# Gate and gain rows spread by DRAM transfers instead of matmuls, the boundary between two layers done one token tile at a time, and bias slabs loaded earlier

**Profiler page.** The page is one execution under the profiler, slowest core; times in us unless marked ns, Lnnn a source line. Parts: engine busy times, 40 slices in busy tenths (PEclk is TensorE's granted clock), DMA queues, the critical chain, the costliest instruction groups (busy, mean ns, idle before and its releaser), DMA issues.

```text
span 2242.2 us, 32987 instructions
## 1 busy us (share of the span) xinstructions
PE 2148.4 (96%) x13650; PEld 1801.0 (80%) x13650; DVE 1486.7 (66%) x1914; ACT 962.2 (43%) x1353; POOL 201.0 (9%) x385
## 2 busy tenths in 40 slices
PE   5979999999889999999999999999999989999997
PEld 3768878887878878876888888787777989988876
DVE  0445879876655888865796666667776878445654
ACT  2324555554334554555632222223446444444443
POOL 2201111100011111100010100000100001000000
PEclk8989999999999999999999999999999999999999
DMA  9989787787598777776484645554875788422253
GB/s 372 400 262 322 275 308 242 273 299 253 158 308 295 251 275 250 240 276 234 146 306 157 218 131 190 159 180 150 281 258 174 230 261 280 135 66 66 89 188 132
DMA packets 225453, 509.57 MB, mean 227 GB/s; under 512 B 36064, under 2 KB 40288, under 8 KB 222752
## 3 DMA queue, kind: packets, MB, share of 16 engines
q1 hardware_dynamic: 170320, 300.23, 40.3%
q0 software_dynamic: 54304, 202.79, 26.4%
q10 hardware_dynamic: 688, 4.55, 0.5%
HBM read 499.13 MB, written 8.39 MB: 226 GB/s over the span
## 4 chain that ended last, share of the span: by engine, by line
PE 76%; DMA 10%; DVE 8%; ACT 3%; issue 2%; SPq 1%; POOL 0%; DVEq 0%; ACTq 0%; POOLq 0%
PE ps L775 22%; PE ps L776 21%; PE ps L777 21%; DMA w_raw<-in_w_in 3%; PE ps L831 3%; DMA ada_raw<-in_ada_w 3%; DVE ada_acc L2176 2%; DVE wl L2256 1%; PE ps L1437 1%; DMA rsw<-in_ada_w 1%; ACT wh L1541 1%; DMA w_raw<-in_mla_in 1%; DMA w_raw<-in_w_out 1%; PE ps L963 1%; DMA ada_fourth<-in_ada_w 1%
## 5 line engine op out<-in xcount | busy, mean ns | idle before, releaser
L2263 DVE TENSOR_TENSOR wl<-w_raw,wh 128x1024 fp32r<-128x1024 f32 x280 | 334.2, 1222 | 228.2 <-ACT wh L1541 227.4
L1541 ACT ACTIVATE wh<-w_raw 128x1024 fp32r<-128x1024 f32 x280 | 291.5, 1056 | 377.2 <-PE ps L777 249.2
L1594 ACT ACTIVATE wh<-w_raw 128x1024 fp32r<-128x1024 f32 x220 | 230.8, 1058 | 433.8 <-PE ps L777 383.6
L2256 DVE TENSOR_TENSOR wl<-w_raw,wh 128x1024 fp32r<-128x1024 f32 x220 | 266.8, 1221 | 176.9 <-ACT wh L1594 176.5
L775 PE MATMUL ps<-hh,wh 128*128 128x256 f32 x1280 | 372.7, 291 | 8.4 <-DVE hl L2316 7.7
L776 PE MATMUL ps<-hh,wl 128*128 128x256 f32 x1280 | 362.1, 283 | 0.0
L777 PE MATMUL ps<-hl,wh 128*128 128x256 f32 x1280 | 361.6, 282 | 0.0
L2176 DVE SCALAR_TENSOR_TENSOR ada_acc<-ada_raw,cpad,ada_acc 128x1024 f32<-128x1024 f32 x264 | 330.9, 1280 | 17.7 <-DMA ada_raw<-in_ada_w 15.6
L775 PEld LDWEIGHTS ps<-hh,wh 128*128 128x128 f32 x1280 | 243.7, 190 | 33.1 <-issue 20.8
L775 PE MATMUL ps<-wh,act_hl 128*128 128x512 f32 x640 | 256.6, 401 | 0.2 <-DVE wl L2256 0.2
L776 PE MATMUL ps<-wh,act_hl 128*128 128x512 f32 x640 | 253.3, 396 | 0.0
(11 more groups left out here) (383 smaller groups left out, 3332.9 us busy)
## 6 DMA issues: line engine op xcount, KB each, us to landing
ada_raw<-in_ada_w POOLq DMA_DIRECT2D x272, 512.0 KB, 5.2
w_raw<-in_w_in SPq DMA_DIRECT2D x208, 512.0 KB, 5.7
w_raw<-in_pool_in SPq DMA_DIRECT2D x72, 512.0 KB, 4.6
w_raw<-in_w_out SPq DMA_DIRECT2D x64, 512.0 KB, 5.5
w_raw<-in_mla_in SPq DMA_DIRECT2D x56, 512.0 KB, 4.7
ada_fourth<-in_ada_w POOLq DMA_DIRECT2D x48, 512.0 KB, 6.0
w_raw<-in_pool_out SPq DMA_DIRECT2D x48, 512.0 KB, 4.9
w_raw<-in_mla_out SPq DMA_DIRECT2D x32, 512.0 KB, 3.8
```

What stands on the lines that cost most here:

```text
L1541: act.activation(wh[:, g % RING, :], w_raw[:, g % RING, :], ACT.Copy).then_inc(w_hi, 1)
L1594: act.activation(wh[:, r, :], w_raw[:, r, :], ACT.Copy).then_inc(w_hi, 1)
L2256: dve.tensor_tensor(wl[:, r, :], w_raw[:, r, :], wh[:, r, :].bitcast(F32), ALU.subtract).then_inc(w_lo, 1)
L2263: dve.tensor_tensor(wl[:, g % RING, :], w_raw[:, g % RING, :], wh[:, g % RING, :].bitcast(F32), ALU.subtract).then_inc(w_lo, 1)
```

**Old kernel.**

| | us |
|---|---|
| median of 3 runs | 2238.98 (2238.47 to 2240.07) |
| profiled execution: its own time | 2243.8 |
| profiled execution: its span | 2242.2 |
| PE busy | 2148.4 (96%) |
| DVE busy | 1486.7 (66%) |
| ACT busy | 962.2 (43%) |
| GpSimd busy | 201.0 (9%) |
| PE waiting for `ada_raw` transfers, 600 to 700 us | 6.8 in 3 waits |

**Task.**

```python
def first_block(x, c, norm_g, w_ada, b_ada, w_in, ..., w_out, final_g):
    c_act = jax.nn.silu(c)
    for l in range(DEPTH):                       # DEPTH = 2
        mod = c_act @ w_ada[l] + b_ada[l]
        shift, scale, gate = jnp.split(mod, 3, axis=-1)
        h = _rmsnorm(x, norm_g[l]) * (1.0 + scale[:, None, :]) + shift[:, None, :]
        z = h @ w_in[l]
        ...
        y = jnp.concatenate([o_fft, o_na, o_ret, o_cv], axis=-1) @ w_out[l]
        x = x + gate[:, None, :] * y
    return _rmsnorm(x, final_g)

def second_block(x, c, ctx, c_ctx, ada_w, ada_b, pre_norm, post_norm, ...):
    for i in range(DEPTH):
        ...
        h_lat = rms_norm(x, pre_norm[i]) * (1 + scale[:, None]) + shift[:, None]
        h_ctx = rms_norm(ctx, pre_norm[i]) * (1 + scale_c) + shift_c
        if is_pool:
            y_lat = pool_branch(h_lat, ...); y_ctx = pool_branch(h_ctx, ...)
        else:
            y_lat, y_ctx = mla_branch(h_lat, h_ctx, ...)
        x = x + gate[:, None] * rms_norm(y_lat, post_norm[i])
        if need_ctx_out:
            ctx = ctx + gate_c * rms_norm(y_ctx, post_norm[i])
    return x
```

**Modification.** Four parts. (1) Gates and the final gain no longer pass through a diagonal and a matmul with ones: PE turns 8 (or 16) columns to rows of 128 in one small matmul (`turn_gate`), ACT copies them out, writes them to a DRAM buffer `rows_d`, and reads each 512-wide row back into all 128 partitions (`wide_row`). This holds for the gates of both first-block layers, the final gain, and the two gates of the pooling layer; the attention layer's gate keeps its matmuls. (2) At the boundary of the first two layers the last quarter is gated, added, squared, rooted and turned one token tile at a time. (3) The sixteen slab loads of the second layer are issued in the output steps of the first (slots 116 to 131) instead of slots 4 to 19 of the second. (4) In the last modulation block of the second layer (16 slots on PE from step 26), steps 27 and 28 take 4 and 1 of its slots instead of 3 and 2.

```diff
-SLAB_SLOTS = ({g: 2 for g in range(20, 28)}, {g: 1 for g in range(4, 20)})
+SLAB_SLOTS = ({g: 2 for g in range(20, 28)}, {g: 1 for g in range(116, 132)})
...
-           **spread(5, 26, [3, 3, 2, 2, 3, 3])}]
+           **spread(5, 26, [3, 4, 1, 2, 3, 3])}]
...
+    rows_d = nc.dram_tensor("rows_d", (6, D), F32, kind="Internal").ap()
...
-        diag = ptr[:, 0, :]
-        row = dec[:, :]
+        gate_rows = (dec[:, :], ptr[:, 0, :])
+        staged = bm[:, 2 * P:3 * P]
+        gain_staged = bm[:, P:2 * P]
+
+        def as_rows(r, c0=0, c1=KT, n=1):
+
+            a = rows_d[r:r + n, c0 * P:c1 * P].rearrange("v (c p) -> c v p", p=P)
+            return a if n > 1 else a[:, 0, :]
+
+        def wide_row(r, q, n=1):
+
+            return bass.AP(rows_d.tensor, r * D + q * GRP, [[0, P], [1, n * GRP]])
...
+                    for layer in range(DEPTH) if l == 0 else ():
+                        if g == min(SLAB_SLOTS[layer]):
+                            if layer:
+                                sp.wait_ge(small_mul, 4)
+                            else:
+                                sp.wait_ge(h_lo, 8)
+                        if g in SLAB_SLOTS[layer]:
+                            first = sum(n for at_, n in SLAB_SLOTS[layer].items() if at_ < g)
+                            for i in range(first, first + SLAB_SLOTS[layer][g]):
+                                slab_load(layer, i // 2, i % 2)
...
-                    pe.wait_ge(xn_ok, l + 1)
                     pe.wait_ge(ada_read, 4 + 6 * l)
-                    for n in range(8):
-                        for kk in range(2):
-                            for t in range(TT):
+                    for t in range(TT):
+                        pe.wait_ge(xn_ok, 2 + t)
+                        for n in range(8):
+                            for kk in range(2):
                                 k = 2 * n + kk
                                 mm = pe.matmul(ps[:, n, kk * SEQ + t * P:kk * SEQ + (t + 1) * P],
                                                x2[:, t, k * P:(k + 1) * P], turn_d[:, t * P:(t + 1) * P],
                                                start=True, stop=True)
-                        mm.then_inc(xT_ps, 1)
+                            if t == TT - 1:
+                                mm.then_inc(xT_ps, 1)
...
+                def turn_gate(half):
+
+                    pe.wait_ge(t_row, 4 * l + 2 * half)
+                    pe.wait_ge(ada_read, ada_event(l, (GATE_AT[l], OUT_STEP + 1)[half]) + 1)
+                    mm = pe.matmul(ps[0:8, 7, 0:P], mod[:, 0, 32 + 8 * half:40 + 8 * half], ident, start=True, stop=True)
+                    if l == 0 and half == 0:
+                        mm = pe.matmul(ps[0:KT, 7, P:2 * P], cl("final_g", 0, KT), ident, start=True, stop=True)
+                    mm.then_inc(t_row, 1)
...
-                def row_of(n):
-
-                    pe.wait_ge(dg_ok, n + 1)
-                    if n > 4 * l:
-                        pe.wait_ge(row_ok, n)
-                    pe.matmul(ps[:, 7, :], ones[:, :], diag, start=True, stop=True).then_inc(row_ps, 1)
...
-            def gate_row(v, q, bank_):
-
-                pe.matmul(ps[:, bank_, :], ones[:, :], dg2(v, q), start=True, stop=True).then_inc(t_ps, 1)
...
+                            pe.wait_ge(t_gp, 1)
+                            pe.wait_ge(t_row, 8)
+                            for v in range(2):
+                                mm = pe.matmul(ps[0:KT, 1, v * P:(v + 1) * P], mod[:, v, 32:48], idm, start=True, stop=True)
+                            mm.then_inc(t_row, 1)
...
-                            gate_row(0, 0, 6)
-                            gate_row(0, 1, 7)
-                            gate_row(1, 0, 4)
-                            gate_row(1, 1, 5)
-                        elif i == 2 and s == 7:
-                            pe.wait_ge(t_mul, 2)
-                            gate_row(1, 2, 6)
-                            gate_row(1, 3, 7)
...
-                    rsqrt_std(var_ok, l + 1, small[:, 42:44], std_ok)
+                    act.activation(small[:, 62:63], small[:, 44:45], ACT.Sqrt)
+                    for t in range(TT):
+                        act.wait_ge(res_ok if t else ssum_ok, 4 if t else 3)
+                        done, n = (ssq_ok, 8) if t else (ssum_ok, 4)
+                        act.activation(sp_[:, t, :], x2[:, t, 3 * GRP:D], ACT.Square, accum_out=small[:, 56 + 4 * t:57 + 4 * t]
+                                       ).then_inc(done, 1)
+                        act.wait_ge(done, n)
+                        act.activation(small[:, 40 + t:41 + t], small[:, 56 + 4 * t:57 + 4 * t], ACT.Sqrt,
+                                       bias=small[:, 42 + t:43 + t], scale=1.0 / D).then_inc(std_ok, 1)
...
-                    if t >= OUT_STEP and (t - OUT_STEP) % 2 == 0:
+                    if t == SMALL_STEP:
+                        act.wait_ge(t_row, 4 * l + 1)
+                        if l == 0:
+                            act.activation(gain_staged[0:KT, :], ps[0:KT, 7, P:2 * P], ACT.Copy)
+                        act.activation(staged[0:8, :], ps[0:8, 7, 0:P], ACT.Copy).then_inc(t_row, 1)
+                        act.wait_ge(t_row, 4 * l + 2)
+                        act.dma_start(as_rows(1 + l, 0, 8), staged[0:8, :]).then_inc(dg_ok, 16)
+                        if l == 0:
+                            act.dma_start(as_rows(0), gain_staged[0:KT, :]).then_inc(dg_ok, 16)
+                    if t == OUT_STEP:
+                        act.wait_ge(dg_ok, 32 * l + 32)
+                        act.wait_ge(rt_p, l * HEADS + HEADS)
+                        act.dma_start(gate_rows[0], wide_row(1 + l, 0)).then_inc(row_ok, 16)
+                        act.wait_ge(na_pv, l * HEADS + HEADS)
+                        act.dma_start(gate_rows[1], wide_row(1 + l, 1)).then_inc(row_ps, 16)
+                    if t == OUT_STEP + 3:
+                        act.wait_ge(t_row, 4 * l + 3)
+                        act.activation(staged[0:8, :], ps[0:8, 7, 0:P], ACT.Copy).then_inc(t_row, 1)
+                        act.wait_ge(t_row, 4 * l + 4)
+                        act.dma_start(as_rows(1 + l, 8), staged[0:8, :]).then_inc(dg_ok, 16)
+                    if t in (OUT_STEP + 4, OUT_STEP + 6):
                         q = (t - OUT_STEP) // 2
-                        n = l * 4 + (2 * q if l else q)
-                        act.wait_ge(row_ps, n + 1)
-                        if q:
-                            act.wait_ge(res_ok, l * 4 + q)
-                        act.activation(row, ps[:, 7, :], ACT.Copy).then_inc(row_ok, 1)
-                        if q and l:
-                            scaled_squares(q - 1)
-                        elif q:
-                            squares(4 + q - 1, q - 1)
-                    elif l and t > OUT_STEP:
+                        act.wait_ge(dg_ok, 32 * l + 48)
+                        act.wait_ge(gated, l * 4 + q - 1)
+                        act.dma_start(gate_rows[q % 2], wide_row(1 + l, q)).then_inc(row_ps if q % 2 else row_ok, 16)
+                    if l and t in (OUT_STEP, OUT_STEP + 3, OUT_STEP + 5, OUT_STEP + 7):
                         q = (t - OUT_STEP) // 2
-                        act.wait_ge(row_ps, 4 + 2 * q + 2)
                         if q:
                             act.wait_ge(xg_ok, q)
-                        act.activation(frow, ps[:, 7, :], ACT.Copy).then_inc(row_ok, 1)
+                        act.dma_start(frow, wide_row(0, q)).then_inc(t_ps, 16)
...
-            def gate_diagonals():
-
-                act.wait_ge(t_gp, 1)
+            def gates_to_rows():
+
+                st_ = gate2(0, 0)[0:KT, 0:2 * P]
+                act.wait_ge(t_row, 9)
                 act.wait_ge(p_olo, 8)
-                act.wait_ge(tabs_in, 32)
+                act.activation(st_, ps[0:KT, 1, 0:2 * P], ACT.Copy).then_inc(t_row, 1)
+                act.wait_ge(t_row, 10)
+                act.dma_start(as_rows(3, 0, KT, 2), st_.rearrange("c (v p) -> c v p", v=2)).then_inc(dg_ok, 16)
+
+            def gate_rows_in():
+
+                act.wait_ge(dg_ok, 96)
                 for v in range(2):
                     for q in range(4):
-                        for j in range(4):
-                            ins = act.activation(dg2(v, q)[:, j * P:(j + 1) * P], idm, ACT.Copy,
-                                                 scale=mod[:, v, 32 + 4 * q + j:33 + 4 * q + j])
-                ins.then_inc(t_dg, 1)
+                        act.dma_start(gate2(v, q), wide_row(3 + v, q)).then_inc(t_ps, 16)
...
-                dve.wait_ge(row_ok, l * 4 + (2 * q if l else q) + 1)
+                dve.wait_ge(row_ps if q % 2 else row_ok, 32 * l + 16 * (q // 2) + 16)
...
+            def last_of_first_layer():
+
+                dve.wait_ge(ssq_ok, 7)
+                link(dve.tensor_reduce(small[:, 40:42], small[:, 53:61].rearrange("p (t q) -> p t q", q=4)[:, :, 0:3], AX_X,
+                                       ALU.add))
```

(102 more changed lines are left out.)

18 lines of the change are left out of this document (6 added, 12 removed).

**Effect.** About level: a run takes 0.28% less time than it did.

| | before | after |
|---|---|---|
| median, us (11 runs each) | 2239.72 (2236.51 to 2243.73) | 2234.02 (2226.06 to 2239.46) |
| ratio | | 0.9972, 95% interval 0.9961 to 0.9984 |
| span of the profiled execution, us | 2242.2 | 2224.4, and 2235.2 in a second trace |
| PE busy, us | 2148.4 | 2136.3 |

The change wins 5.7 us in the median. Its first trace is the shortest of its eleven executions, and says 17.8 us; a second trace of the same kernel says 7.0.

What follows compares the result with a forecast made beforehand. PE was taken to bound the kernel nearly everywhere the change acts, busy 96% of the span. Gains of 15.7 + 3 + 1.5 + 1.5 = 21.7 us, less 2 us for waits, gave 2219 us, 8 in 10 within 2207 to 2231.

Steps and rivals of the forecast that it cites:

- The other parts: Boundary of the first two layers: 3 us of pause and 1.5 of clock; slab loads: 1.5 us; modulation slots: 0.
- 2 us taken back for waits: Where DMA or the DVE chain is nearly the limit, removed PE time becomes waiting for weights: 2 us less gain.
- The price of the wide matmuls: Row spreading, mostly output steps: twenty matmuls at 0.86 us removed, 17.2 us; seven narrow ones add 1.5; net 15.7 us.
- The step that failed: Stretch the slab loads leave, DMA at 0.95 and PE idle 3.0 of 20 us: 1.5 us gained.
- 3 us of pause: Layer boundary, PE idle 577.9 to 584.0 us: halving the first gating, adding and squaring removes about 3 of 6.1 us.
- the second tile's chain hidden behind the first half of the turning: Layer boundary: the second token tile's chain hides behind the first half of the 9.5 us of turning.
- 1 to 2 us of clock: Layer boundary, granted clock 0.83: a shorter pause brings back 1 to 2 us, counted as 1.5.
- The two moved slots of the modulation block: Modulation block: the moved slots are the same work, 0 us.
- The rival: ACT waits for row trips ahead of rounding weights, 2 us at each of a dozen places: about 2243 us; slower 0.05.

Runs made afterwards that it cites:

- a second comparison: The changed kernel run again with no edit, against the kernel before: 2234.25 us against 2241.30, ratio 0.9953 (0.9935 to 0.9970).

**Why the prediction was wrong in size.**

The forecast was 2219 us, about 20 us faster; the change was 5.7 us faster (ratio 0.9972), and 7 us by the medians of a second comparison (ratio 0.9953). The sign and its source were right. All of the gain comes from the matmuls taken off TensorE: with the rows by way of DRAM as all that was left of the change the kernel took 2230.2 us against 2241.3, ratio 0.9946. The other parts, from which 6 us were forecast, gave nothing: with all of them the kernel took 2234.3 us beside it. That difference of 4 us is about what the interval of either ratio leaves open to each side, but the traces show where it comes from. Of the 12.7 us between the 19.7 forecast and the 7 of that comparison, about 10 thus belong to the other parts, the boundary by tiles first and the moved slab loads second, and 2.6 to the matmuls, for which 4.6 us too much was counted and 2 us taken back for waits.

**The price of the wide matmuls was right, the rate at which it turns into time was not.** The forecast counted 15.7 us: 17.2 us of spreading matmuls less 1.5 us for the narrow ones in their place, which are busy 2.5 us. With the rows by way of DRAM alone 11.1 us came. By stage: 2.9 us in the output steps of the first layer for four matmuls (3.4 us), 4.0 in those of the second for eight (6.9), 4.0 in the pooling layer's output for eight (6.9). So the first layer's steps paid nearly in full, and of what is missing half sits in the second layer's output steps and half in the pooling layer's. In the second layer's steps a weight transfer of 16.4 us stands on the chain: the chain of the kernel before has

```profile
997.73 16.43 DMA w_raw<-in_w_out
1014.18 1.07 ACT wh L1541
```

and with the rows alone

```profile
994.35 16.99 DMA w_raw<-in_w_out
1011.36 1.07 ACT wh L1543
```

Both land 60.1 us behind the start of these steps: the transfer did not come earlier when TensorE had less to do. TensorE's waits in these steps went from 7.7 to 8.9 us, and its clock stood at the lower of its two levels for 6.8 us instead of 3.4, from the end of a wait that grew from 3.3 to 5.0 us, which loses 1.7 us more. The two together give back 2.9 of the 6.9 us. The reverse trial says the same: every row matmul issued twice added 17.2 us of TensorE and 12.3 us of time (ratio 1.0055), and only 1.0 us of it in this stage, where the waits fell to 3.4 us and the clock stayed full. That both trials turn about 0.7 of TensorE's time into time is partly luck, as they do it in different stages. In the pooling layer's output, with the rows alone, TensorE's wait for the new context's first tile grew from 0.7 to 1.5 us and one of 0.5 us for weights came, 1.3 us of the 2 to 2.5 missing there, and the rest is open; issuing those eight matmuls twice cost 6.0 us for 6.9. The forecast had named this effect and priced it at 2 us for all its terms; for the rows the shortfall was 4.6, of which up to 1 us is the narrow matmuls' own price.

**The moved slab loads were forecast as a gain of 1.5 us and are none.** The step that failed looked only at the stretch that the loads left, where DMA was at 0.95. There the forecast was too low: moved alone, they shorten the first input steps of the second layer by 6.7 us. Where they went, a stretch in which TensorE had not waited from 480 to 577 us, they cost 6 to 8 us. Moved alone, the stretch grew by 8.0 us: 4.2 us are new waits for weights, 1.7 us are lost to the clock, whose granted share was 0.83 from 550 to 560 us, and another 1.7 us are lost to it at 473 us, ahead of the first moved load (497 us), so by chance. Moved alone they made 1.0004 of the time (0.9986 to 1.0022). With the rest of the change in place, putting them back took 7.2 to 8.0 us off the first stretch and added 3.8 to 6.5 in the second. The reason is not their bytes. Moved alone they brought the traffic from 500 to 590 us from 21.05 to 22.50 MB and the packets under 512 B from 2233 to 7040, and a weight slot took 9.0 us to land instead of 4.8. The changed kernel with the slab loads back moved 22.63 MB in the same stretch with 2312 such packets, and its weight slots landed in 5.6 us. The Trainium skill, page "DMA: Bandwidth & Descriptors", section "Specifications", has 512 B as the smallest transfer at line rate and a read-modify-write below it. The trace agrees in so far as these loads come in runs of 64 floats, 256 B each, and 96 KB of them took 9.1 us to land, as long as the 512 KB of a weight slot beside them. Whether the rewriting or the count of packets is what costs, no run here separates.

**The boundary by tiles was forecast at 3 us of pause and 1 to 2 us of clock won; it costs 1 to 2 us.** From the end of the output matmuls to the first input matmul it took 6.17 us of pause and 9.2 of turning before, 15.4 us, and 4.76 and 11.6 after, 16.4 us. With the rows by way of DRAM and the slab loads in the old place it took 14.9 us joint and 16.7 by tiles. Three things went otherwise than forecast.
- The pause fell by 1.4 us, not by 3. ScalarE still waits for both tiles at the end of the first layer's code (`act.wait_ge(res_ok, l * 4 + 4)` was left in), so the first tile's squaring can't run beside the second tile's addition. The timeline of ScalarE after the change has it idle for 3.29 us, until VectorE's addition of the second tile, which starts at 585.49 us and takes 0.70, is done:

```profile
581.63 1.28 ACT L1643 ACT_TABLE_LOAD   x1
586.21 0.20 ACT L1643 ACTIVATE small<-small 128x1 f32<-128x1 f32 x1 [3.29 <-DVE xb L2295]
```

  The kernel without that wait was not tried, so what it would win is open.
- The forecast saw the second tile's chain hidden behind the first half of the turning, which was so. It did not see that no channel pair is whole until the second half begins. DVE made its first `h` from 594.35 us on, 6.3 us after the turning began, against 2.2 us (586.21) before the change, and TensorE then waited 2.3 us behind the turning. With the old order of the 32 matmuls and all else by tiles that wait was gone and the stretch took 14.7 us instead of 16.7. So the new order costs 2.0 us, and splitting the rest by tile wins 0.2 to 0.7 (against the 14.9 us of the joint boundary beside it and the 15.4 of the kernel before).
- The forecast had 1 to 2 us of clock come back with the shorter pause; none did. The mean over 580 to 600 us stayed at 0.83, and a pause of 4.8 us lowered the clock as one of 6.2 had: it stood at 0.50 from 581.5 to 588.3 us before and from 585.3 to 592.1 us after, and at 1.00 behind that. Matmuls of the turning were recorded at up to 550 ns and at 275. The Trainium skill, page "TensorE: Matmul & The Clock Gate", section "What's actually happening", has the clock at half its rate when cold and full when warm, nothing between. The trace agrees: 0.83 is a mean of stretches at either level.

**The two moved slots of the modulation block** were forecast at 0. No run had them alone. They are in every variant that has the rows, and nothing in the stages points to them.

**The rival was wrong.** It had ScalarE standing behind the trips through DRAM at a dozen places and the kernel at 2243 us. The trips took 3.9 to 12.3 us to land, and the trace shows no instruction that waited for them.

What stays open: the totals don't resolve the 2 us of the slab loads and the 1 to 2 us of the boundary one by one. Only the stage times do, and they are from one or two traces each. The kernel before with the boundary by tiles as its only change was not run.

**What to carry to other kernels.**

PE time removed where PE has begun to wait for weights comes back as waiting: price a saving stage by stage, by whether PE waits there, and count the clock that a longer wait takes as well as the wait. Issuing the work twice shows in which stages PE time is free, but the rate up need not be the rate down: one stage here grew by 1.0 us for 6.9 us more and shrank by 4.0 us for 6.9 us less. Small strided loads moved out of a crowded stretch crowd the one they land in; look at the landing time of the large transfers there before moving them. When a serial boundary is split into tiles, follow the first output of each tile to its first consumer: a consumer that needs both tiles wants the old order, and one leftover wait for the whole may undo the split.

**What the runs showed of the hardware that was not expected.**

With fourteen loads of 96 KB in runs of 256 B in 90 us, where there had been four, the 512 KB weight slots issued among them landed in 7.9 to 9.0 us (three traces) instead of 4.8 to 5.6, at about the same mean rate of the stretch (247 to 264 GB/s against 234 to 251). A single wait of TensorE in otherwise busy steps can cost clock as well: the granted clock stood at half for 6.8 us around the end of a wait of 5.0 us, and for 3.4 us around the end of one of 3.3 us. It need not: the same wait of 2.7 us near 470 us left the clock full in the kernel before and was followed by 3.4 us at half in two other traces. The spread of one program from execution to execution is no sign of a cause: the changed kernel varied by 13 us over eleven executions and by 7 over another six, and three variants with the slab loads in the old place by 1.7, 9.6 and 11.0 us over six each. Row spreading through DRAM, a write of 4 to 16 KB and reads of one 2 KB row into 128 partitions, took 5.4 us to land in the median and cost ACT 0.3 to 0.7 us of issue each.
